# Opening stage of a two-layer decoder kernel: how x arrives, where it is squared, and what TensorE does first

**Profile.** One profiled execution on the slowest core, in us unless ns is written; L12 is line 12 of the kernel. 1 busy time (PEld: TensorE's weight loads), 2 busy tenths in 40 slices (PEclk: granted clock), 3 DMA queues, 4 the chain that ended last, 5 costly groups with the idle time before them and its releaser, 6 DMA issues. The chain is left out here.

```text
span 498.2 us, 7888 instructions; the slowest of 8 cores (495.1 to 498.2 us)
## 1 busy us (share of the span) xinstructions
PE 462.9 (93%) x2796; PEld 393.5 (79%) x2796; DVE 393.9 (79%) x639; ACT 319.9 (64%) x555; POOL 200.8 (40%) x215
## 2 busy tenths in 40 slices
PE   2999999799999999999999999999559899999995
PEld 1899999799999999999999999976256455545552
DVE  3776668577567899999999966688786887888993
ACT  4555567576445688777877644548544787777861
POOL 6534400353232124656555631233100147777770
PEclk9999999899999999999999999999757999999998
DMA  7999997545398888676666685776024699999990
GB/s 193 277 316 307 205 267 232 153 129 170 103 322 251 251 271 250 223 218 213 212 214 209 187 278 187 236 260 187 17 84 133 206 321 330 328 342 311 330 315 26
DMA packets 35467, 112.89 MB, mean 227 GB/s; under 512 B 3609, under 2 KB 9161, under 8 KB 35427
## 3 DMA queue, kind: packets, MB, share of 16 engines
q1 hardware_dynamic: 33072, 110.30, 69.6%
q10 hardware_dynamic: 2227, 2.03, 2.4%
q0 software_dynamic: 128, 0.05, 0.1%
HBM read 110.92 MB, written 1.45 MB: 226 GB/s over the span
## 5 line engine op out<-in xcount | busy, mean ns | idle before, releaser
L828 DVE TENSOR_TENSOR w_l<-raw_a,w_h 128x1024 fp32r<-128x1024 f32 x129 | 158.7, 1247 | 28.3 <-ACT w_h L575 27.5
L1233 PE MATMUL ps<-hn_s,w_h 128*128 128x392 f32 x480 | 143.9, 369 | 0.4
L575 ACT ACTIVATE w_h<-raw_a 128x1024 fp32r<-128x1024 f32 x129 | 132.7, 1048 | 16.9 <-DMA raw_a<-stream 11.8
L1234 PE MATMUL ps<-hn_s,w_l 128*128 128x196 f32 x480 | 121.8, 254 | 0.0
L1234 PEld LDWEIGHTS ps<-hn_s,w_l 128*128 128x128 f32 x480 | 92.5, 193 | 0.0
L1233 PEld LDWEIGHTS ps<-hn_s,w_h 128*128 128x128 f32 x480 | 90.9, 189 | 1.7 <-issue 1.4
L1233 PE MATMUL ps<-act_s,w_h 128*128 128x392 f32 x304 | 89.2, 365 | 1.0 <-DVE w_l L828 0.6
L828 DVE TENSOR_TENSOR w_l<-raw_b,w_h 128x1024 fp32r<-128x1024 f32 x60 | 73.1, 1242 | 13.7 <-ACT w_h L575 13.7
L1234 PE MATMUL ps<-act_s,w_l 128*128 128x196 f32 x304 | 76.7, 252 | 0.0
L575 ACT ACTIVATE w_h<-raw_b 128x1024 fp32r<-128x1024 f32 x60 | 61.2, 1047 | 5.0 <-PE ps L1304 3.0
L511 POOL TENSOR_TENSOR ff_p<-ff_c 128x196 f32<-128x196 f32 x22 | 37.5, 1702 | 56.4 <-ACT ff_c L673 56.4
(11 more groups left out here) (182 smaller groups left out, 797.6 us busy)
## 6 DMA issues: line engine op xcount, KB each, us to landing
raw_a<-stream SPq DMA_DIRECT2D x136, 512.0 KB, 6.3
raw_b<-stream SPq DMA_DIRECT2D x64, 512.0 KB, 6.4
mix_w<-ws_t SPq DMA_DIRECT2D x4, 528.0 KB, 8.9
mix_b<-b_s SPq DMA_DIRECT2D x4, 392.0 KB, 9.7
rel_lines<-line_sb ACTq DMA_DIRECT2D x1, 1138.5 KB, 14.4
h<-x_t SPq DMA_DIRECT2D x8, 130.0 KB, 7.2
bias<-rel_lines ACTq DMA_DIRECT2D x1, 845.2 KB
out<-h SPq DMA_DIRECT2D x2, 138.0 KB
```

The source lines that it names most:

```text
L575: act.activation(halves(c)[0], raw(c), ACT.Copy).then_inc(hi_split, 1)
L828: dve.tensor_tensor(halves(c)[1], raw(c), halves(c)[0].bitcast(F32), ALU.subtract)\
L1233: pe.matmul(both, stat_h, mov, start=start, stop=False)
L1234: return pe.matmul(both[:, 0], stat_l, mov_h, start=False, stop=stop)
```

**Timings so far.**

- time, median of 3 runs (lowest to highest): 499.79 us (499.10 to 500.79)
- profiled execution: its own time, its span: 499.95 us, 498.2 us
- spans of the 8 cores: 495.1 to 498.2 us
- busy share: TensorE, VectorE, ScalarE, GpSimd: 93%, 79%, 64%, 40%
- granted TensorE clock, mean of the span: 0.969
- DMA: moved, mean rate: 112.89 MB, 227 GB/s
- first value matmul starts (core 0): 8.55 us
- third, sixth value tile start: 24.55, 34.29 us

**Computes.**

```python
def rms_norm(x, gain):
    return x * rsqrt(mean(x * x, -1) + EPS) * gain
def sgu_mixer(h, w_in, v_gain, w_s, b_s, w_out):       # layer 0
    u, v = split(gelu(h @ w_in))                       # 1024 -> 2 x 2048
    v = rms_norm(v, v_gain)                            # 16 groups of 128 features
    s = einsum('gts,bcsgd->bctgd', tril(w_s), v) + b_s # inside chunks of 128 tokens
    return (u * s) @ w_out
...
h = h + sgu_mixer(rms_norm(h, mix_norm[0]), ...)
h = h + conv_glu_ffn(rms_norm(h, ffn_norm[0]), ...)
h = h + swa_mixer(rms_norm(h, mix_norm[1]), ...)       # layer 1: window attention
h = h + conv_glu_ffn(rms_norm(h, ffn_norm[1]), ...)
```

**Change tried.** x comes in two transfers of four tiles each, the first ahead of weight chunk 0 and the second behind it, each contiguous in memory for a partition; the 32 norm gains come in a small transfer of their own, and the rest of the parameters and the rows go behind chunk 4. ScalarE makes all eight squares; GpSimd adds four of them and VectorE the other four. TensorE issues 24 products of a 128 x 128 tile of ones, whose output nothing reads. The sum over partitions moves into the middle of tile 2, the spread into the middle of tile 3, and the lines' product behind tile 5. Tile 3 gets a bank of its own; the transposes of tiles 0, 1 and 2 all come behind tile 4.

```diff
-V_BANKS = (0, 1, 5) + tuple((g + 1) % 2 for g in range(3, GROUPS))
+V_BANKS = (0, 1, 5, 6) + tuple((g + 1) % 2 for g in range(4, GROUPS))
+WARM = 24
-POOL_TILES = 5
+FIRST_ADDS = 3
...
-            load(0)
-            sp.dma_start(colp[:], cols).then_inc(params_landed, 16)
-            for d in range(KT):
-                sp.dma_start(h[:, d, :], x_t[d]).then_inc(x_landed[d], 16)
-            load(1)
-            sp.dma_start(rowp[:], rows.partition_broadcast(P)).then_inc(rows_landed, 16)
-            for c in range(2, CHUNKS):
+            sp.dma_start(h[:, 0:4, :], x_t[0]).then_inc(x_landed[0], 16)
+            sp.dma_start(colp[:, 0:PC_CONV], cols[:, 0:PC_CONV]).then_inc(norms_landed, 16)
+            load(0)
+            sp.dma_start(h[:, 4:8, :], x_t[1]).then_inc(x_landed[1], 16)
+            for c in range(1, CHUNKS):
                 load(c)
+                if c == 4:
+                    sp.dma_start(colp[:, PC_CONV:], cols[:, PC_CONV:]).then_inc(params_landed, 16)
+                    sp.dma_start(rowp[:], rows).then_inc(rows_landed, 16)
...
+            def first_stats():                                   # GpSimd
+                for i in range(1, 4):
+                    pool.wait_ge(x_squared, i + 1)
...
+                    pool.tensor_tensor(sq_sum[:], squares[0] if i == 1 else sq_sum[:], squares[i], ALU.add)\
+                        .then_inc(sq_added, 1)
...
-            advance(1 - AHEAD)                                   # ScalarE
-            act.wait_ge(params_landed, 16)
+            act.wait_ge(norms_landed, 16)
             for d in range(KT):
-                act.wait_ge(x_landed[d], 16)
+                act.wait_ge(x_landed[d // 4], 16)
                 spread_hi(0, d, PC_MIX)
-            for d in range(POOL_TILES, KT):
-                act.activation(sq_last[:, d - POOL_TILES, :], h[:, d, :], ACT.Square).then_inc(x_squared, 1)
-            advance(0)
+                if d == 3:
+                    advance(1 - AHEAD)
+            advance(2 - AHEAD)
+            for d in range(KT):
+                act.activation(squares[d], h[:, d, :], ACT.Square).then_inc(x_squared, 1)
+                if d == 3:
+                    advance(3 - AHEAD)
+            advance(2)
...
             for d in range(KT):                                  # VectorE
-                dve.wait_ge(x_landed[d], 16)
+                dve.wait_ge(x_landed[d // 4], 16)
                 spread_lo(0, d, PC_MIX)
+                if d == 3:
+                    advance(1 - AHEAD)
+            advance(3 - AHEAD)
...
+            dve.wait_ge(sq_added, FIRST_ADDS)
+            dve.wait_ge(sq_joined, 3)
+            dve.tensor_tensor(sq_sum[:], sq_sum[:], squares[4], ALU.add).then_inc(sq_joined, 1)
+            advance(4 - AHEAD)
             means(0)
-            advance(0)
+            advance(1)
             diagonals(0)
             row(0)
...
+            pe.wait_ge(consts_ready, 1)                          # TensorE
+            for i in range(WARM):
+                pe.matmul(ps[:, 4, 0:P], ones[:], ones[:], start=True, stop=True)
             for g in range(GROUPS):
-                value_tile(g)
-                if g == 0:
+                value_tile(g, range(KT // 2))
+                if g == 2:
+                    sums(0)
+                if g == 3:
+                    spread(0, 3)
+                value_tile(g, range(KT // 2, KT))
+                if g == 5:
 
                     pe.wait_ge(rel_landed, 16 * 3)
-                    pe.matmul(ps[0:HEADS, 6, 0:LINE], rel_sb[:], onehot_sb[:], start=True, stop=True)\
+                    pe.wait_ge(row_ready, 1)
+                    pe.matmul(ps[0:HEADS, SUMS, 0:LINE], rel_sb[:], onehot_sb[:], start=True, stop=True)\
                         .then_inc(lines_summed, 1)
-                    sums(0)
-                if g == 1:
-                    spread(0, 3)
-                if g >= 2:
+                if g == 4:
+                    turn_values(0)
+                    turn_values(1)
+                if g >= 4:
                     turn_values(g - 2)
```

More of the change, by code:

```diff
@@ L223, in build @@
         ones_r = sb("ones_r", [1, NQ], F32R)
-        sq_last = mix_w[:, 0:KT - POOL_TILES, 0:XW]
+        squares = [sq[:, 0, :], sq[:, 1, :]] + [mix_w[:, i, 0:XW] for i in range(6)]
         act_h, act_l = act_s[:, :, 0, :], act_s[:, :, 1, :]
@@ L248, in blk @@
             return slice(b * P, (b + 1) * P)
+        norms_landed = sem("norms_landed")
         params_landed = sem("params_landed")
@@ L252, in build @@
         rel_landed = sem("rel_landed")
-        x_landed = [sem(f"x_landed{d}") for d in range(KT)]
+        x_landed = [sem(f"x_landed{d}") for d in range(2)]
         raw_landed = [sem(f"raw_landed{i}") for i in range(RAW_A + RAW_B)]
@@ L429, in stats @@
                 w = cols_.stop - cols_.start
[L431 to L437, removed]
+                made = (KT - 1) * (n - 1)
+                added_ = FIRST_ADDS + KT * (n - 1)
+                for d in range(KT):
+                    pool.wait_ge(out_free, (n - 1) * KT + d + 1)
                     x = h[:, d, cols_]
@@ L445, in stats @@
                     pool.tensor_tensor(sq_sum[:, 0:w], sq_sum[:, 0:w], sq[:, d % 2, 0:w], ALU.add)\
+                        .then_inc(sq_added, 1)
+            def first_stats():
+                for i in range(1, 4):
+                    pool.wait_ge(x_squared, i + 1)
+                    if i > 1:
+                        pool.wait_ge(sq_added, i - 1)
+                    pool.tensor_tensor(sq_sum[:], squares[0] if i == 1 else sq_sum[:], squares[i], ALU.add)\
                         .then_inc(sq_added, 1)
@@ L459, in _ @@
                                pattern=[[-1, P]], channel_multiplier=1).then_inc(consts_ready, 1)
+            first_stats()
             pool.dma_start(rel_sb[:], rel).then_inc(rel_landed, 16)
@@ L462, in _ @@
             pool.dma_start(masked_sb[:], masked).then_inc(rel_landed, 16)
-            stats(0, slice(0, XW))
             root(0)
@@ L586, in _ @@
             act.activation(half_neg[:], ones[:, 0:HEADS], ACT.Copy, scale=-0.5).then_inc(powers_ready, 1)
-            advance(1 - AHEAD)
-            act.wait_ge(params_landed, 16)
+            act.wait_ge(norms_landed, 16)
             for d in range(KT):
-                act.wait_ge(x_landed[d], 16)
+                act.wait_ge(x_landed[d // 4], 16)
                 spread_hi(0, d, PC_MIX)
-            for d in range(POOL_TILES, KT):
-                act.activation(sq_last[:, d - POOL_TILES, :], h[:, d, :], ACT.Square).then_inc(x_squared, 1)
-            advance(0)
+                if d == 3:
+                    advance(1 - AHEAD)
+            advance(2 - AHEAD)
+            for d in range(KT):
+                act.activation(squares[d], h[:, d, :], ACT.Square).then_inc(x_squared, 1)
+                if d == 3:
+                    advance(3 - AHEAD)
+            advance(2)
             def square_values(j):
@@ L687, in conv_bias @@
                                    bias=gain(pc + 3), scale=gain(pc + 2)).then_inc(conv_0, 1)
+            act.wait_ge(params_landed, 16)
             for pp in range(PAIRS + 3):
@@ L871, in add_halves @@
                 dve.tensor_tensor(x, ps[:, bank, WIN:2 * WIN], x, ALU.add).then_inc(out_free, 1)
-            advance(1 - AHEAD)
-            dve.wait_ge(params_landed, 16)
+            dve.wait_ge(norms_landed, 16)
             for d in range(KT):
-                dve.wait_ge(x_landed[d], 16)
+                dve.wait_ge(x_landed[d // 4], 16)
                 spread_lo(0, d, PC_MIX)
-            for i in range(1, KT - POOL_TILES):
-                dve.wait_ge(x_squared, i + 1)
-                if i >= 2:
-                    dve.wait_ge(sq_joined, i - 1)
-                dve.tensor_tensor(sq_last[:, 0, :], sq_last[:, 0, :], sq_last[:, i, :], ALU.add).then_inc(sq_joined, 1)
@@ L884, in _ @@
[L884 to L887, removed]
+                if d == 3:
+                    advance(1 - AHEAD)
+            advance(3 - AHEAD)
+            for i in range(1, 4):
+                dve.wait_ge(x_squared, 4 + i + 1)
+                if i > 1:
+                    dve.wait_ge(sq_joined, i - 1)
+                so_far = squares[4]
+                dve.tensor_tensor(so_far, so_far, squares[4 + i], ALU.add).then_inc(sq_joined, 1)
@@ L888, in _ @@
+            dve.wait_ge(sq_added, FIRST_ADDS)
+            dve.wait_ge(sq_joined, 3)
+            dve.tensor_tensor(sq_sum[:], sq_sum[:], squares[4], ALU.add).then_inc(sq_joined, 1)
+            advance(4 - AHEAD)
             means(0)
-            advance(0)
+            advance(1)
             diagonals(0)
             row(0)
-            dve.wait_ge(lines_summed, 1)
-            dve.wait_ge(rel_landed, 16 * 3)
-            dve.tensor_tensor(line_sb[:], ps[0:HEADS, 6, 0:LINE], masked_sb[:], ALU.add).then_inc(lines_ready, 1)
@@ L895, in _, with small_tables @@
[L895 to L900, removed]
+            def small_tables():
```

(48 more changed lines are left out.)

**Predicted.** TensorE was taken as the bound from tile 2 on, so tile 5's start counts: 5.2 us earlier, less 0.6 for the lines' product, less 0.2 for late stages, gives 4.4 us gained, 495.4 us; range 493.2 to 498.4.

**After the run.** Change in run time: -0.25%.

| | before | changed |
|---|---|---|
| time, median of 20 runs | 499.92 us | 498.60 us |
| ratio, 95% interval | | 0.9975 (0.9964 to 0.9985): 1.25 us |
| profiled execution: its own time, span | 499.95, 498.2 us | 498.07, 496.3 us |
| spans of the 8 cores in it | 495.1 to 498.2 us | 492.8 to 496.3 us |
| value tile 5 starts, core 0 | 34.29 us | 30.07 us |

A forecast was written before the change was run, and what follows sets the result against it.

The forecast's parts named there:

- That TensorE bounds the value stage from tile 2 on: Value stage: TensorE is the bound from tile 2 on, without a gap, at 2.88 us a tile and 0.33 for transposes.
- When x and the first chunks are there: Opening: x's first half lands near 5.3 us, chunk 0 near 7, second half near 8.7; all low parts done at 13.0.
- When the root of the mean square is there: Ahead of the spread: joins end at 17.4 us, sums 19.4, diagonals near 22.9; spread waits under a microsecond, tile 4 at 24.9.
- Tile 5, forecast at 29.05 us on core 0: Value stage: tile 5 starts at 29.05 us, after tile 4 from 24.9 and three transposes; 5.2 us earlier than before.
- The base of the sum: Start of value tile 5 in the kernel before, 34.29 us, from which the 5.2 us gain was counted.
- The idle products, counted as full speed for tiles 0 and 1: Opening on TensorE: idle products end before 10 us and leave full speed; tile 0 ends at 13.3, tile 1 at 17.1.
- The product behind tile 5 (the lines' product) gives back 0.6: Behind value tile 5: the lines' product costs 0.6 us of the 5.2 gained, leaving 4.6.
- The rest shifts whole, less 0.2: After the opening: the stream follows and DMA-bound late stages, from 400 us on, shift whole; 0.2 us taken off, leaving 4.4.
- The way to the other side: Opening: speed lost in tile 0's holes, x's second half at 12 us, tiles 1 and 2 at half speed; time 500.4 us.

**Why the prediction gave over three times too much.**

The main cause: the opening was shortened by less than forecast. The sixth value tile (tile 5) starts 3.3 us sooner on the median core (33.72 to 30.45 us), where the forecast had 5.2; when weight chunk 24 is split, 2.5 us are left (83.3 to 80.8), where the forecast had 4.6. And these 2.5 us did not reach the end whole: the mean span of the 8 cores fell by 1.4 to 1.7 us (from 495.90 and 496.20 in two series to 494.54), the time by 1.25. For a part of this second loss the runs show the place. Near 90 us TensorE waits 3.1 us for scaled values in both kernels, and behind the wait its clock falls to half on most cores. With 13 idle products filling that wait in both kernels, the mean span of the changed kernel is 1.4 to 1.7 us shorter and that of the kernel before 1.0, and the change is worth 2.1 us.

**That TensorE bounds the value stage from tile 2 on, at 3.21 us a tile and without a gap.** Right once the root is there: tiles 6 and 7 of the changed kernel start 3.20 us apart on core 0.

**When x and the first chunks are there.** The forecast had the first half of x near 5.3, chunk 0 near 7, the second half near 8.7 us. On core 0 VectorE's rows begin at 5.72, at 9.15 (ScalarE began the chunk's high part at 8.07) and at 10.45: chunk 0 was a microsecond later. It was partly made good, since a low part of x took 0.42 us, not the 0.78 read from the kernel before, where GpSimd was squaring beside it. With the new arrival of x put into the kernel before, where GpSimd still squares, four low parts took 3.32 us; with the old arrival put into the changed kernel, four took 1.70. So this is GpSimd's doing, not the arrival's. The low parts were done at 12.2 us; the forecast said 13.0.

**When the root of the mean square is there.** Forecast: the squares joined at 17.4, their sums over partitions at 19.4, diagonals at 22.9, a spread that waits under a microsecond, tile 4 at 24.9. Measured on core 0: 18.8, 19.7, 23.6, a wait of 0.92, tile 4 at 25.75. The chain ran as forecast, 0.3 to 1.4 us late, since VectorE waited for ScalarE's high parts (0.39 and 0.96 us), took 1.62 us for a chunk's low part while GpSimd was adding, and 0.68 us for each join. The wait ahead of the spread is where the opening's end is set: the diagonals came at 24.0 us on the median core, not earlier than before (23.1), and the gain is that three and a half tiles stand ahead of them instead of two. Before, the spread started at 23.7 us on the median core and on six cores without a wait, as tile 1 at half clock ended no sooner.

**Tile 5, forecast at 29.05 us on core 0.** It started at 30.07 there: 0.85 us came from the root chain, the rest from the way from tile 4 to tile 5, 4.32 us instead of 4.15, with a 0.24 us wait for Gelu between the three transposes that now follow each other. (The forecast's own terms, tile 4 at 24.9, 2.88 for the tile and 0.33 for each transpose, give 28.8; the 29.05 stands without a reason for the difference.)

**The base of the sum, tile 5 at 34.29 us before.** This was one core, read as if it stood for all. The eight cores ranged from 32.93 to 34.29, core 0 was the last of them, and the median was 33.72. Against 30.45 after, that is 3.3 us won, not 5.2. This term, how much sooner tile 5 starts, is the step that failed most. It was 2.0 us too large: 1.0 by the estimate on core 0 (tile 5 at 30.07 and not 29.05) and 1.0 by the choice of the core (34.29 against 33.72 before, 30.07 against 30.45 after).

**The idle products, counted as full speed for tiles 0 and 1.** Wrong for tile 0 on four of 8 cores: there the clock fell again near 11 us and tile 0 ran at half speed for 3.4 us. Tile 1 ran at full speed on all 8 (2.9 to 3.1 us). Such cores lost little by it, as TensorE then waited for the root anyway: their tile 5 started at 30.18 to 31.09 us, the others' at 30.07 to 30.64. The idle products matter all the same. Taking them away moved tile 5 by 0.6 us and the mean span by 0.8, and the time was then that of the kernel before (ratio 1.0008, 0.9992 to 1.0024). Putting them into the kernel before moved nothing, as the clock had fallen again before tile 1, which still took 4.8 to 5.7 us there.

**The product behind tile 5 (the lines' product) gives back 0.6.** Right: tile 6 follows tile 5 after 3.88 us instead of 3.2.

**The rest shifts whole, less 0.2.** This step failed. The late stage is bound by DMA as forecast (0.99 of the engines' time before, 1.01 after, from 400 to 450 us) and did start earlier, but of the 2.5 us at chunk 24 only 1.4 to 1.7 us of mean span are left. With the wait near 90 us filled in both kernels nearly all arrives: 2.2 us at chunk 24 in the mean of the cores (2.5 on the median core, as one core of the changed kernel was late in that execution), 2.1 us of mean span. That points at the stretch behind that wait, and not at the late stage, as the place where the shift is not whole. Last, the time is that of the slowest core. In the runs the slowest core's span lies 2.2 us above the mean in the changed kernel, 1.9 in the kernel before, and 1.6 in both with the wait filled, so unequal falls of the clock add to the time. By an estimate from the mean clocks, the slowest core of the changed kernel spends 32.1 us at half speed in a run, the mean core 27.9.

**The way to the other side, 500.4 us, with x's second half at 12 us and tiles 1 and 2 at half speed.** It did not happen: x's last low part was done by 12.2 us, and tiles 1 and 2 ran at full speed. The speed was lost around tile 0 on four cores only, and won back before tile 1.

**What of the change did it.** The new arrival of x alone, in the old order, brings 2.1 us at chunk 24 (and 0.6 at the end, where its cores meet 6.0 us of half speed). The changed kernel with the old arrival brings 1.7 us at chunk 24 and keeps 1.6 of it. Both together bring 2.5: they overlap. That both shorten the same way to the root would explain it, but was not tried by itself; the new arrival in the old order also brought tile 1 to full speed. In the mean span the new arrival adds nothing measurable to the new order (494.54 against 494.61 us), though tile 5 starts 0.8 us sooner with it. The idle products are worth 0.8 us of mean span in the new kernel. The order of the products and the squares on ScalarE were changed only together.

Of the 8 cores of one execution of the changed kernel, behind the same 3.1 us wait, one keeps full speed, four spend 3.4 us at half and three 6.8 us. The Trainium skill ("TensorE: Matmul & The Clock Gate", Part 1: The HAM clock gate) says that activity releases a clock gate on TensorE, and that the same kernel meets the transition at different places from run to run. The runs agree: over 20 of them the mean clock of one core, core 4, lies between 0.961 and 0.978.

What stays open: why the fall of the clock near 90 us costs the changed kernel 0.4 to 0.7 us more than the kernel before. The profiled executions differ in the time at half speed there (4.3 and 3.4 us a core), but over all runs filling the wait took away as much in both (3.2 and 3.3 us), so more half speed is not the answer. Open too is why taking the idle products away costs more at the end (0.8 us of mean span) than at tile 5 (0.6), while 0.8 us at tile 5 from the arrival of x are worth nothing there.

**What to carry to other kernels.**

Read the start of the stage on all cores before it goes into a sum; here one core alone made the base 0.6 us too late. Time won on TensorE passes every later wait, and where the clock falls behind one of them part of it can be lost again: 13 idle products in such a wait brought 1.4 to 1.7 us of mean span here, as much as the whole change. Idle products ahead of the first real one help only if the clock is still up when the tile that needs it comes, and only by what the next wait leaves: they were worth 0.8 us in the new order and nothing in the old one, where the clock fell again first.

**What the runs showed of the hardware.**

- TensorE's clock. Behind a wait of 3.1 us the granted clock fell to half on seven of 8 cores in the changed kernel and six of 8 before, and stayed at full on the others behind the same wait; with 3.15 us of idle products in it, it stayed at 1.00 on all. Behind the idle products of the opening a shorter pause did it too: on cores 1 and 3 TensorE waited 1.9 and 1.8 us, ran the first eight and ten matmuls of tile 0 at full speed, and the clock fell; on core 0, after 1.8 us, it did not.
- VectorE beside GpSimd. The low part of a tile of x, an operation with two inputs from SBUF, took 0.42 us with GpSimd at rest and 0.78 us with GpSimd multiplying and adding beside it (4.67 us for six; 0.61 to 0.83 us where only the arrival of x was changed). The Trainium skill ("SBUF — State Buffer", SBUF: two separate sides) says that the two engines share a pair of ports as an exclusive lock; the traces agree in direction, with 0.36 us a tile lost.
